# A two-layer hybrid trunk: most of the adaLN product summed on VectorE, TensorE left with its column products

## The chip, the cores and the metric

The kernel runs on one core of one Trainium2 chip. The metric is the device time of one execution in microseconds (us). All data are float32.

## The reference, cut to what matters

```python
cond = jax.nn.silu(c)                         # c: (1, 1024)
for l in range(2):
    mod = cond @ w_ada[l] + b_ada[l]          # w_ada: (2, 1024, 6144)
    sh_m, sc_m, gt_m, sh_f, sc_f, gt_f = split(mod, 6)
    h = rms(x, g_norm_mix[l]) * (1 + sc_m) + sh_m          # x: (1, 512, 1024)
    ... # projection, GLA, sparse attention and RWKV-7 branches, merged
    x = x + gt_m * (merged @ w_out[l])
    h2 = rms(x, g_norm_ffn[l]) * (1 + sc_f) + sh_f
    x = x + gt_f * peer(h2)                   # 8 heads x 16 experts a token, rows gathered from 16384
```

The change touches only how `mod` is computed. For each of the two layers it is a product of one row of 1024 numbers with a matrix of 1024 by 6144, 25 MB, so 50 MB are read once. All other results depend on it: the first four groups of layer 0 are the shift and scale of the first norm, groups 4 to 11 the rest of layer 0, groups 12 to 23 layer 1.

## The kernel before, in words

The 512 tokens are worked on in two halves of 256; two layers times two halves are four laps, 0 to 3. A lap is the whole mixer of a layer for one half (RWKV-7 projections, its chunk recurrence, GLA, sparse attention, the merge, the output projection), then the routing that picks the experts. The experts of lap e, 256 gathers of 1 MB each by POOL (L1965), one dot product each on VectorE (L1546), a small chain on ScalarE (L1117 to L1121) and four products each on TensorE (L625), run during lap e+1, and those of lap 3 at the end alone. Between laps 1 to 3 and their experts the work is interleaved by hand.

**Tables.** `STEPS` holds, for PE, ACT and DVE and each lap, a string of digits. Each call of `place()` in the stream of an engine reads one digit and issues so many steps of the side work (`expert_steps`, in lap 0 `ada_steps`) right there, in program order. An engine never runs ahead of its order: a step that waits holds everything behind it.

**adaLN before.** `w_ada` is cut into 24 groups of 512 columns (`ADA` = 12 a layer), each in two blocks (kh = 0, 1) of 4 x 128 rows, 1 MB, loaded by POOL (L1971) into the six `row` buffers that the gathers use later (`RING` = 6; block b waits on `ada_used` of block b - 6). Per group n, `ada_strips` multiplies the four row slices of each block with the spread condition (`condb`), 8 products of 128x32 by 128x512, into four strips of 32 partitions of one PSUM bank (L637); ScalarE copies the bank to `a_sum[n % 2]` (L1183 for groups 0 to 3, L1128 for the others); `ada_columns` (L642) multiplies four 128x128 pieces of it with a column of `sc` that adds the four strips, and so turns the 512 numbers into four columns over the partitions. VectorE adds `b_ada` (L1626, L1564). Groups 0 to 3 stand ahead of lap 0's first norm; groups 4 to 23 are steps in the tables of lap 0.

**Lap 0 on VectorE around it.** In order: the bias of groups 0 to 3 (L1626), the first norm (L1616, 8 tiles, with a place ahead of it and one in its middle), 14 mixes of projection tiles (L1643, L1645), among them the decay sums (L1657 to L1674), then the keys' scaling (L1684), L1690, L1692, L1696, L1703, L1705 and L1707, whose end raises `rk_ready`. TensorE's recurrence waits for that signal: its first products are L760, then L767 to L861, five stages a unit of (tile, half of the heads), four units, each begun five stages after the one before. The sums of `mu` (L693 after the recurrence) and the rest of the lap follow.

Of the kernel before, what the change touches and what calls it, by code (L numbers as in the profile page):

```python
# [256 lines left out]
DIGITS = "0123456789abcdefghijklmnopqrstuvwxyzABCDEFGHIJKLMNOPQRSTUVWXYZ"  # L257
STEPS = {
    "PE": (
        "00000000000201100000023100302100000010010000001200022101010000105001000001000110000100000001",  # L260
        "100000000000012030300d02041100220600020020400601000195019003002001002100000001000000101000000010002000000010002000000"
        "000300000000000000201000130000000000002001200000000130010003000000000010000010000011001000000000001030000000003000000"
        "000000002001000000002000010000001000020000001000000000200200200000020000024100140000000010130121000000322000001230200"
        "000000000220100400000030100040000001200101111000020010001301110110030100110100110101001101010011011000000100000030000"
        "0060100100020003000001110012000110001020100000000005001",
        "100048051110102101002200010100140101113052000200002a0000f000000301001100100000000001000000110000000030000000210100100"
        "000000000000000000020000200020000000000000013000000030000000050000000001000030100000000100000100000021000000001010000"
        "000020000000001001010002000000000010000100100000100000001011000000201122003100000100000000160100111010201010011202012"
        "000000000001310001000200000600142000100010000100002010011020003100004110000013010100000100101000230000000000000010101"
        "5000000000000010200300001000001101100101020000003201100000300120010200111100000001",  # L270
        "00020000020010011001200000001000000002040004000015302050f300a00002000100030000000000000020002000002000000100010100000"
        "001100200001000000200000120000000010101000000000000000100000000000101000001201000000001002000000020000010000000101200"
        "000000001000101030200001000001000000010000001010000000010100100100301000010002000100000005022000020200010040110211003"
        "000100000000000200200010100000000000011100100021001020200000220041010012100110001000100014000250011100000020113000400"
        "0000120002000001300000200101100010006030001010010111000004000100000040010001000010020000000010104000000200000001",
    ),
    "ACT": (
        "00000001000100104000000000110000100001010100100000000000203001",
        "200000000030j00010043001202430000276000010004158000004902112120120320120213000541001200202103120102002112011113002003"
        "000020062430400101510101021410000310221101001000031001012000060002030101110202000202010202012301310101030002001010011"  # L280
        "100100311000104",
        "210b07100043001000020001100310c001500010000101020300a4073211111421110120010230412102101223001120013000213001050000030"
        "30101000a030041102011101001311020230124001200100003120006000000351010010103000110101020010310000200023000000011001400"
        "0210004101201200400004",
        "021000000030012000111001000000117000010000223000030084o20131230112410040000300101113200310002312004012111011043001000"
        "001000008131000321411001200110400100000010012000000000000520004060200010140002010300010623061000001050004100011001002"
        "00020233040010000013050200000200100000000000020002201011000001",
    ),
    "DVE": (
        "00000000000000000010000000000000000000000000000000000000000000000000000000000000000000000000000001",  # L290
        "100739091091060465514100000000c80000110001020100110003011101001100101010100110100000212002011010000001001200013101120"
        "300010001002200010001002001100210011025001403600030207501000320130001801120000000100000240000300000110101001010001010"
        "01000110100002010100010010010001010011010001000110011007003a0510100010001",
        "10p320412010003099202120003000110325500301010000040210001200101010100101001000000311011100201101000000300111020010120"
        "1120100000110110000110002002002101010017010110070110030a10021111120001001c0204050000000001001000220000220102001003000"
        "0000000201000002010000000001201012002a400001000600020213112001",
        "4102300030111001010611101000120182101100430070000032m0000000010221000201000010000110011120112010010010000001000001140"
        "001201001010000001000023004020101010010321237000100108004022050000000501000000000101230320000000002000200101001000010"
        "00001030000011120000000002000000330011000010401003010100043g30010400002000140003000205030001",
    ),  # L300
}

# [25 lines left out]
def trunk(nc, fixed, cols, consts, x_t, w_ada, w_in, w_small, w_uq, w_iq, w_mac, w_mb, w_out, w_pq, uv, out):  # L328
    ctx = ExitStack()
    with ctx:  # L330
# [162 lines left out]
        routed, soft_in, soft_out = sem("routed"), sem("soft_in"), sem("soft_out")  # L493
        ada_landed = [sem(f"ada_landed{i}") for i in range(RING)]
        ada_used = [sem(f"ada_used{i}") for i in range(RING)]
        ad_filled, ad_copied, mod_filled, mod_taken = sem("ad_filled"), sem("ad_copied"), sem("mod_filled"), sem("mod_taken")
        const_set, cond_ready, cond_spread = sem("const_set"), sem("cond_ready"), sem("cond_spread")
        rstd_ready, scaled = sem("rstd_ready"), sem("scaled")
        end_squares, end_sum, end_rstd, end_out = sem("final_squares"), sem("final_sum"), sem("final_rstd"), sem("final_out")
# [82 lines left out]
        def _(pe):  # L582
# [54 lines left out]
                        last = mm(ps[32 * k:32 * k + 32, :], condb[:, 4 * kh + k, :], w[:, k, :], start=(kh == 0), stop=(kh == 1))  # L637
                    last.then_inc(done if kh else ada_used[b % RING], 1)

            def ada_columns(ps, n):  # L640
                for j in range(4):
                    last = mm(ps[:, j:j + 1], a_sum[n % 2][:, j * P:(j + 1) * P], sc[:, 4:5], start=True, stop=True)  # L642
                    if j == 0:
                        last.then_inc(ada_used[(2 * n + 1) % RING], 1)
                return last

            def ada_steps():
                for n in range(ADA_FIRST, L * ADA + 1):
                    pe.wait_ge(ad_copied, n)
                    if n < L * ADA:  # L650
                        ada_strips(acc_ps[0], n, ad_filled)
                        yield True
                    if n > ADA_FIRST:
                        if n - 1 == ADA:
                            pe.wait_ge(mod_taken, 1)
                        ada_columns(acc_ps[1][:, 4 * n - 4:4 * n], n - 1).then_inc(mod_filled, 1)
                        yield True

            pe.wait_ge(loaded, 16 * 5)
            for lap in range(LAPS):  # L660
# [55 lines left out]
                if lap == 0:  # L716
                    pe.wait_ge(cond_spread, 1)
                    for n in range(ADA_FIRST + 1):
                        if n < ADA_FIRST:
                            ada_strips(opened("ad", n), n, filled("ad", n))  # L720
                        if n:
                            ps = opened("mod", n - 1)
                            pe.wait_ge(ad_copied, n)
                            ada_columns(ps, n - 1).then_inc(filled("mod", n - 1), 1)

                w = v3(arrive("rw3")[:, 0:2048], 8)
                for i in range(2):
# [351 lines left out]
        def _(act):  # L1079
# [42 lines left out]
                    yield True  # L1122
                unit_copy(UNITS * e + UNITS - 1)

            def ada_steps():
                for n in range(ADA_FIRST, L * ADA):
                    act.wait_ge(ad_filled, n - ADA_FIRST + 1)
                    A(a_sum[n % 2], acc_ps[0][:, :], ACT.Copy)  # L1128
                    act.drain().then_inc(ad_copied, 1)
                    yield True  # L1130

            act.wait_ge(loaded, 16 * 5)
            act.wait_ge(const_set, 1)
            A(cond[:], fix[:, 0:KD], ACT.Silu)
# [1 line left out]
            for lap in range(LAPS):  # L1136
                l, h = lap // 2, lap % 2
                hs = half_of(h)
                modc = modc_all[:, 48 * l:48 * l + 48]
                turns = Turns(expert_steps(lap - 1) if lap else ada_steps(), STEPS["ACT"][lap])  # L1140

                def cl(name, i=0, n=1):
                    o = l * NCOL + COLS[name] + i
# [282 lines left out]
        def _(dve):  # L1426
# [600 lines left out]
```

## Time and profile before

| | us |
|---|---|
| median of 3 runs | 4078.35 (4077.44 to 4078.89) |
| the profiled execution, its time | 4096.53 |
| its span, first to last instruction | 4094.5 |
| busy in the span: TensorE products | 3004.4 |
| VectorE | 2476.3 |
| ScalarE | 1631.2 |
| lap 0, until the first gathered rows are multiplied | about 657 |

The table is read from the top: the profiled execution took 18 us more than the median, so a difference is formed inside it and then added to the median. The share of busy time is a mean over four laps and a tail with different limits; the rows below are of stretches.

### The profile page before, as it was taken

To read this page: it belongs to the slowest core of one execution; us is meant where nothing else is said; L and a number is where in the kernel's file an instruction comes from. 1 tells how busy PE (TensorE), PEld (TensorE's weight loads), DVE (VectorE), ACT (ScalarE), POOL (GpSimd) and SP (SyncE) were. 2 spreads that over 40 slices of the span, in tenths; PEclk is the share of its full clock that TensorE was granted. 3 is DMA by queue.
4 is the path that set the end of the run, shared out by engine and by line. 5 is a ranking of instruction groups with operands and counts; after the bars stand their busy time and mean duration, and the time that the engine had idled before them with its cause. 6 is when DMAs were issued, how large, how long until landed. Compare 5 with 4: busy or idle time off the path is not lost.

```text
span 4094.5 us, 63355 instructions
## 1 busy us (share of the span) xinstructions
PE 3004.4 (73%) x22136; PEld 1869.3 (46%) x22136; DVE 2476.3 (60%) x6188; ACT 1631.2 (40%) x4715; POOL 1167.0 (29%) x1076
## 2 busy tenths in 40 slices
PE   7989987657889895758788887557988894444444
PEld 4676874324545573425546565225555561001001
DVE  1432319986457728986555538986468549955444
ACT  2214113553454523553464424533553533333333
POOL 2100002343333301343333311333323312443332
PEclk8879998768789996867889998678989996555555
DMA  9702346999999955999999976889999976999997
GB/s 355 265 2 98 119 134 253 395 367 356 347 370 407 359 208 214 381 366 346 362 376 391 371 285 230 334 344 355 387 363 385 383 298 270 398 402 421 421 420 316
DMA packets 235294, 1315.56 MB, mean 321 GB/s; under 512 B 21216, under 2 KB 35168, under 8 KB 103904
## 3 DMA queue, kind: packets, MB, share of 16 engines
q0 software_dynamic: 160512, 1124.14, 69.3%
q1 hardware_dynamic: 74464, 187.38, 12.7%
q8 instruction: 175, 2.87, 0.3%
q14 instruction: 143, 1.17, 0.1%
HBM read 1309.34 MB, written 2.10 MB: 320 GB/s over the span
## 4 chain that ended last, share of the span: by engine, by line
PE 39%; DVE 21%; DMA 21%; ACT 7%; issue 7%; DVEq 2%; ACTq 1%; POOL 1%; another core or an unknown queue 0%; POOLq 0%; SPq 0%
DMA row<-uv,e_idx 19%; DVE row L1546 8%; PE bank L693 8%; PE bank L707 7%; PE bank L625 6%; PE bank L960 4%; PE bank L1026 3%; DVE reg L1443 2%; PE bank L797 1%; DVE reg L1438 1%; PE bank L879 1%; ACT e_diag L1121 1%; ACT e_wg L1119 1%; PE bank L637 1%; DVE reg L1448 1%
## 5 line engine op out<-in xcount | busy, mean ns | idle before, releaser
L1965 POOL DMA_INDIRECT row<-uv,e_idx x1024 | 1130.8, 1104 | 2755.2 <-PE bank L625 1872.0
L1546 DVE CUSTOM_DVE_ANT_0 row<-row,e_rep 128x1024 f32<-128x1024 f32 x1024 | 1239.8, 1225 | 760.6 <-DMA row<-uv,e_idx 699.3
L625 PE MATMUL bank<-row,e_diag 128*32 128x256 f32 x8192 | 836.1, 505 | 805.9 <-ACT e_diag L1121 769.2
L625 PEld LDWEIGHTS bank<-row,e_diag 128*32 128x32 f32 x8192 | 204.3, 125 | 1349.6 <-ACT e_diag L1121 1058.1
L1117 ACT ACTIVATE e_ge<-e_dot 128x1 f32<-128x1 f32 x1024 | 205.6, 201 | 1271.1 <-DVE e_dot L1546 1186.5
L707 PE MATMUL bank<-hT,weights 128*128 128x256 f32 (+2 forms) x2176 | 530.3, 401 | 33.1 <-ACT hT L1189 23.6
L707 PEld LDWEIGHTS bank<-hT,weights 128*128 128x128 f32 (+2 forms) x2176 | 414.7, 195 | 150.8 <-issue 43.4
L693 PE MATMUL bank<-hT,weights 128*128 128x256 f32 x1536 | 359.8, 386 | 2.2 <-ACTq L1379 2.0
L1121 ACT ACTIVATE e_diag<-mask,e_wg 128x32 f32<-128x32 f32 x1024 | 329.2, 321 | 74.0 <-issue 3.8
L1119 ACT ACTIVATE e_wg<-e_gate,e_ge 128x1 f32<-128x1 f32 x1024 | 301.5, 294 | 73.8 <-issue 3.5
L693 PEld LDWEIGHTS bank<-hT,weights 128*128 128x128 f32 x1536 | 289.7, 192 | 64.0 <-issue 23.4
L960 PE MATMUL bank<-reg,weights 128*128 128x256 f32 x768 | 185.6, 385 | 1.8 <-DVE reg L1888 1.8
L960 PEld LDWEIGHTS bank<-reg,weights 128*128 128x128 f32 x768 | 144.2, 191 | 33.6 <-issue 12.3
L1438 DVE MAX8 reg<-reg 128x8 f32<-128x128 f32 (+1 forms) x384 | 97.7, 323 | 94.1 <-ACTq L1387 90.7
L797 PE MATMUL bank<-reg 64*64 64x64 f32 x2560 | 116.2, 252 | 16.4 <-ACTq L1263 14.1
L1888 DVE SCALAR_TENSOR_TENSOR reg<-reg,bank 128x256 f32<-128x256 f32 x96 | 40.3, 420 | 141.0 <-PE bank L960 120.0
L1026 PE MATMUL bank<-reg,weights 128*128 128x256 f32 x512 | 117.6, 389 | 8.5 <-DVEq L1893 7.7
L797 PEld LDWEIGHTS bank<-reg 64*64 64x64 f32 x2560 | 102.4, 162 | 45.9 <-ACTq L1263 23.4
L1160 ACT ACTIVATE reg<-bank 128x256 f32<-128x256 f32 (+3 forms) x128 | 49.4, 386 | 180.6 <-PE bank L707 154.3
L1443 DVE FIND_INDEX8 reg<-reg 128x8 uint32<-128x128 f32 (+1 forms) x384 | 118.8, 330 | 0.4 <-issue 0.3
L1347 ACT ACTIVATE reg<-bank 128x256 f32<-128x256 f32 x96 | 36.1, 376 | 194.6 <-PE bank L693 170.4
L1026 PEld LDWEIGHTS bank<-reg,weights 128*128 128x128 f32 x512 | 97.9, 194 | 28.3 <-DVEq L1893 8.9
(273 smaller groups left out, 3587.7 us busy)
## 6 DMA issues: line engine op xcount, KB each, us to landing
row<-w_ada POOLq DMA_DIRECT2D x48, 1024.0 KB, 9.8
weights<-w_mac SPq DMA_DIRECT2D x64, 768.0 KB
weights<-w_in SPq DMA_DIRECT2D x44, 1024.0 KB
weights<-w_mb SPq DMA_DIRECT2D x32, 768.0 KB
weights<-w_out SPq DMA_DIRECT2D x16, 1024.0 KB
weights<-w_pq SPq DMA_DIRECT2D x16, 1024.0 KB
row<-uv,e_idx POOLq DMA_INDIRECT x1024
weights<-w_in SPq DMA_DIRECT2D x8, 1056.0 KB
```

Source lines behind the costliest of these rows:

```text
L625: last = mm(acc_ps[g % 2][c * QT:(c + 1) * QT, 0:2 * P], e_diag[:, n % RING, :], row[n % RING][:, D + c * 2 * P:D + (c + 1) * 2 * P], star ...
L693: last = mm(ps[:, 0:n], a, b, start=(i == 0), stop=(i == len(parts) - 1))
L707: last = mm(ps[p0:p0 + m, 0:SH], w[:, k, j:j + m], hT[:, 4 * kh + k, :], start=(kh == 0 and k == 0), stop=(kh == 1 and k == 3))
L797: last = mm(ps[b, i * 64:(i + 1) * 64], a_[b, x, :], b_[b, x, :], start=True, stop=True)
L960: last = mm(ps[:, 0:SH], w[:, 8 + k, :], y[:, k, :], start=(k == 0), stop=(k == 3))
L1026: last = mm(ps[:, 0:SH], w[:, k, j * P:(j + 1) * P], m_o[:, 4 * kh + k, :], start=(kh == 0 and k == 0), stop=(kh == 1 and k == 3))
L1117: A(e_ge[:, r:r + 1], e_dot[:, r:r + 1], ACT.Gelu)
L1119: A(e_wg[:, r:r + 1], e_gate[:, j:j + 1], ACT.Copy, scale=e_ge[:, r:r + 1])
L1121: A(e_diag[:, r, :], mask, ACT.Copy, scale=e_wg[:, r:r + 1]).then_inc(diag_ready, 1)
L1443: V.max_index(places[:, g, 8 * r:8 * r + 8], vals[:, g, 8 * r:8 * r + 8], src[:, g, :])
L1546: V.tensor_tensor_reduce(row[r][:, 0:D], row[r][:, 0:D], e_rep[g % 2], 1.0, 0.0, ALU.mult, ALU.add, e_dot[:, r:r + 1]).then_inc(dots, 1)
L1965: pool.indirect_dma_start(row[r], None, uv, bass.IndirectOffsetOnAxis(ap=e_idx[:, j:j + 1], axis=0)).then_inc(rows_landed[r], 16)
```

## The change

Groups 0 to 3 stay as they are. Groups 4 to 23 lose their strips on TensorE and their copy on ScalarE. In their place VectorE multiplies the eight row slices of a group, 128x512 each, with one column of `cond` each and adds them up in `a_sum` (one TENSOR_SCALAR and seven SCALAR_TENSOR_TENSOR, each followed by a drain, since each reads what the one before wrote). A step of VectorE's table is now two such instructions, four steps a group, 80 in all, beside the two steps that take the finished modulation. TensorE's `ada_columns` sums over the 128 partitions with a column of ones; a step of its table is one group, 20 in all. The semaphore `ad_summed` leads from VectorE to TensorE; VectorE waits ahead of a group until TensorE has taken the group but one before, and ahead of a block until it has landed. A block's buffer is freed by VectorE's last read of it. ScalarE has no steps in lap 0 any more. The tables of laps 1 to 3 hold the same steps with many digits changed (for TensorE in lap 3 they place 275 steps in place of 278, and the rest follows at the end of the lap).

```diff
--- before.py
+++ after.py
@@ -257,46 +257,46 @@
 DIGITS = "0123456789abcdefghijklmnopqrstuvwxyzABCDEFGHIJKLMNOPQRSTUVWXYZ"
 STEPS = {
     "PE": (
-        "00000000000201100000023100302100000010010000001200022101010000105001000001000110000100000001",
...
+        "00000000000001010000010110100001000000000010000001000000000010009000001",
...
     "ACT": (
-        "00000001000100104000000000110000100001010100100000000000203001",
...
+        "",
...
     "DVE": (
-        "00000000000000000010000000000000000000000000000000000000000000000000000000000000000000000000000001",
...
+        "00022065001a0200000313002000000201100011020000266222006730000001",
...
@@ -493,7 +493,7 @@
         routed, soft_in, soft_out = sem("routed"), sem("soft_in"), sem("soft_out")
         ada_landed = [sem(f"ada_landed{i}") for i in range(RING)]
         ada_used = [sem(f"ada_used{i}") for i in range(RING)]
-        ad_filled, ad_copied, mod_filled, mod_taken = sem("ad_filled"), sem("ad_copied"), sem("mod_filled"), sem("mod_taken")
+        ad_copied, ad_summed, mod_filled, mod_taken = sem("ad_copied"), sem("ad_summed"), sem("mod_filled"), sem("mod_taken")
         const_set, cond_ready, cond_spread = sem("const_set"), sem("cond_ready"), sem("cond_spread")
         rstd_ready, scaled = sem("rstd_ready"), sem("scaled")
         end_squares, end_sum, end_rstd, end_out = sem("final_squares"), sem("final_sum"), sem("final_rstd"), sem("final_out")
@@ -637,24 +637,20 @@
                         last = mm(ps[32 * k:32 * k + 32, :], condb[:, 4 * kh + k, :], w[:, k, :], start=(kh == 0), stop=(kh == 1))
                     last.then_inc(done if kh else ada_used[b % RING], 1)
 
-            def ada_columns(ps, n):
+            def ada_columns(ps, n, rows):
                 for j in range(4):
-                    last = mm(ps[:, j:j + 1], a_sum[n % 2][:, j * P:(j + 1) * P], sc[:, 4:5], start=True, stop=True)
-                    if j == 0:
+                    last = mm(ps[:, j:j + 1], a_sum[n % 2][:, j * P:(j + 1) * P], rows, start=True, stop=True)
+                    if n < ADA_FIRST and j == 0:
                         last.then_inc(ada_used[(2 * n + 1) % RING], 1)
                 return last
 
             def ada_steps():
-                for n in range(ADA_FIRST, L * ADA + 1):
-                    pe.wait_ge(ad_copied, n)
-                    if n < L * ADA:
-                        ada_strips(acc_ps[0], n, ad_filled)
-                        yield True
-                    if n > ADA_FIRST:
-                        if n - 1 == ADA:
-                            pe.wait_ge(mod_taken, 1)
-                        ada_columns(acc_ps[1][:, 4 * n - 4:4 * n], n - 1).then_inc(mod_filled, 1)
-                        yield True
+                for n in range(ADA_FIRST, L * ADA):
+                    if n == ADA:
+                        pe.wait_ge(mod_taken, 1)
+                    pe.wait_ge(ad_summed, n - ADA_FIRST + 1)
+                    ada_columns(acc_ps[1][:, 4 * n:4 * n + 4], n, ones[:, 0:1]).then_inc(mod_filled, 1)
+                    yield True
 
             pe.wait_ge(loaded, 16 * 5)
             for lap in range(LAPS):
@@ -721,7 +717,7 @@
                         if n:
                             ps = opened("mod", n - 1)
                             pe.wait_ge(ad_copied, n)
-                            ada_columns(ps, n - 1).then_inc(filled("mod", n - 1), 1)
+                            ada_columns(ps, n - 1, sc[:, 4:5]).then_inc(filled("mod", n - 1), 1)
 
                 w = v3(arrive("rw3")[:, 0:2048], 8)
                 for i in range(2):
@@ -1122,13 +1118,6 @@
                     yield True
                 unit_copy(UNITS * e + UNITS - 1)
 
-            def ada_steps():
-                for n in range(ADA_FIRST, L * ADA):
-                    act.wait_ge(ad_filled, n - ADA_FIRST + 1)
-                    A(a_sum[n % 2], acc_ps[0][:, :], ACT.Copy)
-                    act.drain().then_inc(ad_copied, 1)
-                    yield True
-
             act.wait_ge(loaded, 16 * 5)
             act.wait_ge(const_set, 1)
             A(cond[:], fix[:, 0:KD], ACT.Silu)
@@ -1137,7 +1126,7 @@
                 l, h = lap // 2, lap % 2
                 hs = half_of(h)
                 modc = modc_all[:, 48 * l:48 * l + 48]
-                turns = Turns(expert_steps(lap - 1) if lap else ada_steps(), STEPS["ACT"][lap])
+                turns = Turns(expert_steps(lap - 1), STEPS["ACT"][lap]) if lap else Turns()
 
                 def cl(name, i=0, n=1):
                     o = l * NCOL + COLS[name] + i
@@ -1555,9 +1544,37 @@
                                        scalar=1.0, in1=cl_of(l, ("g_norm_mix", "g_norm_ffn")[w], 0, KD), op0=ALU.add, op1=ALU.mult)
                 dve.drain()
 
+            def ada_sum(n, kh, k0):
+                b, to = 2 * n + kh, a_sum[n % 2]
+                w = v3(row[b % RING], 4)
+                if kh == 0 and k0 == 0:
+                    if n < ADA_FIRST + 2:
+                        last = (0, "mod", n - 2)
+                        dve.wait_ge(B.filled(last), B.turn(last) + 1)
+                    else:
+                        dve.wait_ge(mod_filled, n - 1 - ADA_FIRST)
+                if k0 == 0:
+                    dve.wait_ge(ada_landed[b % RING], 16 * (b // RING + 1))
+                for k in (k0, k0 + 1):
+                    if kh == 0 and k == 0:
+                        V.tensor_scalar(to, w[:, 0, :], cond[:, 0:1], None, ALU.mult)
+                    else:
+                        last = V.scalar_tensor_tensor(out=to, in0=w[:, k, :], scalar=cond[:, 4 * kh + k:4 * kh + k + 1], in1=to, op0=ALU.mult, op1=ALU.add)
+                        if k == 3:
+                            last.then_inc(ada_used[b % RING], 1)
+                    if kh and k == 3:
+                        dve.drain().then_inc(ad_summed, 1)
+                    else:
+                        dve.drain()
+
             def ada_steps():
                 for l in range(L):
                     first = 0 if l else ADA_FIRST
+                    for g in range(first, ADA):
+                        for kh in range(2):
+                            for k0 in (0, 2):
+                                ada_sum(ADA * l + g, kh, k0)
+                                yield True
                     dve.wait_ge(mod_filled, ADA * (l + 1) - ADA_FIRST)
                     dve.sem_inc(passed, 1)
                     to = modc_all[:, 48 * l + 4 * first:48 * (l + 1)]
```

## Rows read from the trace of the kernel before

**Rows 1.** Stretches: us, PE, PEld, DVE, ACT, POOL busy (instructions), granted clock, DMA share, GB/s.
```profile
0.00:657.00 657.00, 567.21 (x3764) 435.66 (x3765) 201.59 (x617) 165.45 (x381) 40.20 (x57) 0.89 0.45 158
657.00:1530.00 873.00, 683.59 (x5190) 427.52 (x5190) 594.89 (x1391) 404.52 (x1145) 288.63 (x252) 0.83 0.91 354
1530.00:2430.00 900.00, 695.67 (x5326) 445.62 (x5325) 592.98 (x1504) 404.46 (x1167) 289.06 (x256) 0.83 0.89 349
2430.00:3390.00 960.00, 746.44 (x5636) 490.21 (x5634) 658.94 (x1678) 415.97 (x1200) 292.95 (x256) 0.86 0.85 331
3390.00:4094.50 704.50, 311.49 (x2224) 70.31 (x2224) 427.91 (x1000) 240.82 (x826) 256.12 (x256) 0.54 0.94 385
```

**Rows 2.** The chain that ended last, in order of time: start us, us, what.
```profile
125.53 1.85 PE bank L637 x16
...
135.38 1.85 PE bank L637 x16
...
162.55 5.86 DMA row<-w_ada
168.45 1.71 PE bank L637 x8
170.16 2.00 PE bank L760 x4
...
179.14 3.48 PE bank L637 x16
...
185.56 3.31 PE bank L637 x16
...
197.20 1.07 PE bank L760 x7
...
224.74 1.07 PE bank L760 x7
```

**Rows 3.** Groups of lap 0: line engine op, xcount, busy us, mean ns, idle before.
```profile
L637 PE MATMUL bank<-row,e_rep 128*32 128x512 f32 x384 | 59.9, 737 | 15.4 <-DMA row<-w_ada 11.7 <-ACTq L1129 2.4 <-issue 1.3
...
L642 PE MATMUL bank<-sc,e_rep 128*128 128x1 f32 x192 | 27.6, 265 | 0.0
```

**Rows 4.** Groups of VectorE over the whole span, same columns.
```profile
L1863 DVE SCALAR_TENSOR_TENSOR reg<-reg 128x512 f32<-128x512 f32 x6 | 4.5, 748 | 0.2
...
L1861 DVE TENSOR_SCALAR reg<-reg 128x512 f32<-128x512 f32 x2 | 1.0, 513 | 0.1
...
L1878 DVE TENSOR_SCALAR reg<-reg 128x512 f32<-128x512 f32 x2 | 0.9, 428 | 0.2
```

**Rows 5.** VectorE in order of time: start us, us, what, idle before it.
```profile
41.24 0.16 DVE L1626 TENSOR_TENSOR modc<-bank,allcols 128x4 f32<-128x4 f32 x1 [10.16 <-PE bank L642]
...
43.48 3.25 DVE L1616 SCALAR_TENSOR_TENSOR hT<-xT,gains,rstd 128x256 f32<-128x256 f32 x8
65.50 0.43 DVE L1643 TENSOR_TENSOR reg<-reg 128x256 f32<-128x256 f32 x1 [18.77 <-ACTq L1209]
...
93.63 0.43 DVE L1643 TENSOR_TENSOR reg<-reg 128x256 f32<-128x256 f32 x1 [23.69 <-ACTq L1209]
...
158.44 1.22 DVE L1690 SCALAR_TENSOR_TENSOR reg<-reg 128x1024 f32<-128x1024 f32 x1
...
166.06 1.22 DVE L1707 TENSOR_TENSOR reg<-reg 128x1024 f32<-128x1024 f32 x1
...
172.20 0.69 DVE L1728 TENSOR_TENSOR reg<-bank,con 128x512 f32<-128x512 f32 x1 [4.18 <-PE bank L760]
```

**Rows 6.** Two dependent sums of 512 in a row, lap 1, VectorE in order of time.
```profile
1265.06 1.59 DVE L1863 SCALAR_TENSOR_TENSOR reg<-reg 128x512 f32<-128x512 f32 x2
```

**Rows 7.** The stretch before rk_ready, columns as in rows 1.
```profile
41.30:168.00 126.70, 116.62 (x672) 72.31 (x672) 36.95 (x83) 35.97 (x80) 25.72 (x35) 0.90 0.95 352
```

**Rows 8.** Stretches around the start of the recurrence, columns as in rows 1.
```profile
158.00:170.00 12.00, 9.94 (x64) 3.27 (x64) 8.38 (x13) 3.55 (x5) 2.97 (x4) 0.81 0.94 344
170.00:187.00 17.00, 16.34 (x102) 9.76 (x102) 5.47 (x11) 2.45 (x5) 0.75 (x1) 0.60 0.49 185
```

More of the change, by code:

```diff
@@ L259 @@
     "PE": (
-        "00000000000201100000023100302100000010010000001200022101010000105001000001000110000100000001",
-        "100000000000012030300d02041100220600020020400601000195019003002001002100000001000000101000000010002000000010002000000"
-        "000300000000000000201000130000000000002001200000000130010003000000000010000010000011001000000000001030000000003000000"
-        "000000002001000000002000010000001000020000001000000000200200200000020000024100140000000010130121000000322000001230200"
@@ L264 @@
[L264 to L273, printed above, removed]
@@ L274 @@
-        "000100000000000200200010100000000000011100100021001020200000220041010012100110001000100014000250011100000020113000400"
-        "0000120002000001300000200101100010006030001010010111000004000100000040010001000010020000000010104000000200000001",
+        "00000000000001010000010110100001000000000010000001000000000010009000001",
+        "10000000000002112012077201130022060002002010540d500000008003002001002100000001000000100010000010002000000010002000000"
+        "000300000000000000201000120100000000011002100000000400100003000000000000010010000011010000000001010020000000003000000"
@@ new lines @@
+        "000000020001000000001101000000010000200000000100000000110200200000020000040000008000000100130121000000403000001230200"
+        "000000000103010400000000001501100001200111101000200011011020100102030100110100110011010010101011011000000010000001200"
+        "0060101000110003000001100202000110001010020000000050001",
+        "100b0105021010210111020010001203010111130600020021090000f000000122000100100000000001000000000000002030000000120100001"
+        "000000000001100000000000200020000000000000120010000301000003100000000000100030100000000100000100000001200000001010000"
@@ new lines @@
+        "010100000001000001010011000000000010000100100000100000001011000000201122004100000000000000160101010101020101011200212"
+        "000000000000320000104001003000241000100010100000002011020100050001002000001402000100001000101000030001000000000400000"
+        "5000000000000010120200001000004000000110020000012000202000300030001021011010000001",
+        "00002000020010011001200000001000000000207001100016005130p000003001000100003000000000000011002000000020000100001001000"
+        "000100030001000000200000120000000001200000000000000000010000000000101000002101000000000000003000200000100000010030000"
@@ L276 @@
+        "000000001000300031000001001000000000000100001010000000100100101000301000010000120000000005040000022000003100030013000"
+        "001003000000000301000002000000000000011100100050000010200010210200040002200002100010000050000160020100000001240021000"
+        "0100004010000001030000020020000110006030010001001111000004000100000110300100000010020000000001020000001000101",
     ),
     "ACT": (
-        "00000001000100104000000000110000100001010100100000000000203001",
-        "200000000030j00010043001202430000276000010004158000004902112120120320120213000541001200202103120102002112011113002003"
@@ L280 @@
[L280 to L285, printed above, removed]
@@ L286 @@
-        "001000008131000321411001200110400100000010012000000000000520004060200010140002010300010623061000001050004100011001002"
-        "00020233040010000013050200000200100000000000020002201011000001",
+        "",
+        "200000000030b3223301020120243000040b0000100050490000220b0112120121220230010210631001200210203120111002113001111002000"
+        "100060064611011011410101021410000200421101000004001001100102122010103101110110200301010202003121202103010011001010101"
+        "100130100204",
@@ new lines @@
+        "120b07100043000100020001100310802206001000010203015027073211110341020120010230412102101232002020012100213001021023021"
+        "000020006340131103020001001230020050124002200001021100511000030013012010000040110100021021200000201040000000020006000"
+        "10000130210214300000111",
+        "0300000000300120002010010000001152000100002230000300h0j20131230112500130000300102103200400002312004012111011008000000"
+        "000010009211200121500100120110301100000020001100000020000310600410101024000000000060010902070000001420000400010101011"
@@ L288 @@
+        "0000402400032000005030000400010000010000000000120004000100100001",
     ),
     "DVE": (
-        "00000000000000000010000000000000000000000000000000000000000000000000000000000000000000000000000001",
-        "100739091091060465514100000000c80000110001020100110003011101001100101010100110100000212002011010000001001200013101120"
-        "300010001002200010001002001100210011025001403600030207501000320130001801120000000100000240000300000110101001010001010"
-        "01000110100002010100010010010001010011010001000110011007003a0510100010001",
@@ L294 @@
[L294 to L298, printed above, removed]
@@ L299 @@
-        "00001030000011120000000002000000330011000010401003010100043g30010400002000140003000205030001",
+        "00022065001a0200000313002000000201100011020000266222006730000001",
+        "100554438810070735600500000000j10000110001020100110011021101002000101010100110100002012001111010000001002100013101120"
+        "300010010002200010001001100200210101025001138030000039300000440110010207120000000001007010000000020000030001010001010"
+        "01000110100001010100200010010010010011001001000110011007004933000021",
@@ new lines @@
+        "01p503121100030729200320003000204020a00201010000040210001200101010100101000010002200111102001101000000300111020010120"
+        "1120100000011110000110002101002101010014030102701010020b110300140000010a300201300005000000000041010030000021010022000"
+        "0000000003000002010000000001201120002a410020022000110240112001",
+        "2304000040111001010611002000023036400000600271060040e0000000010221000201000010000110011310021010010010000000100001122"
+        "001201001010000001000022113020101010014200500200033106350002032000000006000000011000220006000001000100000002210000100"
@@ L300 @@
+        "000401000000112000000000110000002000510000101050020100100528904010010000040102121002050120001",
     ),
```

## Prediction

> **What bounds the kernel now.** I read the stretches of time first [rows 1]. Lap 0, to 657 us, has TensorE busy for 567 of them and DMA at a share of 0.45: it is set by TensorE. Laps 1 to 3 have DMA at 0.91, 0.89 and 0.85 with no engine full, the tail 0.94: they are set by the gathers and by how evenly the tables let them run. All adaLN work lies in lap 0, so that is where the change has its arithmetic; in the laps behind, it changes only the tables.
>
> Then I read the chain that ended last through the first 200 us [rows 2]. It runs over TensorE, and the strips (L637) stand on it again and again with about 1.85 us a group, sometimes with a landing of `w_ada` before them. The groups of instructions give the totals: 59.9 us for the strips of 24 groups, 2.5 us each, and 27.6 us for the column products, 1.15 us each [rows 3]. Taken alone this promises some 20 x 1.9 = 38 us. The reader should not stop there: TensorE's chain in this stretch leads to one signal, `rk_ready`, which VectorE raises after L1707 [rows 5]. What VectorE has to do before it is the question.
>
> **VectorE's new work.** The operation exists in the kernel already: L1863 is a SCALAR_TENSOR_TENSOR of 128x512 from SBUF with a pointer scalar and itself as second input, 748 ns [rows 4]. Two in a row, the second reading what the first wrote, take 1.59 us [rows 6], so start to start is 1.59 - 0.75 = 0.84 us. TENSOR_SCALAR of this shape takes 513 or 428 ns [rows 4]; with the same 0.09 us behind it I take 0.60. A group is 0.60 + 7 x 0.84 = 6.5 us, a step 1.62 us, twenty groups 130 us.
>
> **Where the table puts it.** Reading the new table of VectorE for lap 0 digit by digit against the order of its places: 4 steps stand ahead of the first norm, 6 in its middle, 5 before the first mix, 1 and 10 before the second and third, and so on; 78 of the 82 stand ahead of `rk_ready`, 33 of them in the last 9 us of the old order, from the place ahead of L1690 (158.44) to L1707's end at 167.3 [rows 5]. Of the 78 one takes the modulation of layer 0 (about 1 us), 77 are sums: 19 groups and one step, 19 x 6.5 + 1.4 = 125 us.
>
> The stretch from 41.3 us, when VectorE has taken group 2, to 168 is 126.7 us long and VectorE is busy in it for 36.95 [rows 7]. The sum is 36.95 + about 4 for the drains behind some 60 of the 83 instructions (0.07 us each, as from 65.50 + 0.43 to the next start) + 125 + 1 = 167 us without any waiting. So `rk_ready` can't come before 41.3 + 167 = 208 us; now it comes at 167.3. That is 41 us later.
>
> Does VectorE wait in between as well? Walking its order with these prices: groups 4 to 6 want their blocks from 41 us on, at the time at which they land now; it reaches the first mix at about 70 us instead of 65.5, the third at about 90 instead of 93.6, and since its own uses free the buffers evenly and TensorE, without strips, runs ahead of it, nothing later in the walk is late for it. DMA is at 0.95 until 168 [rows 7] and needs about 2.7 us for a block at its pace, VectorE 3.25, so landings keep up. I add nothing in the middle and up to 12 us for the range.
>
> **From rk_ready on.** Now TensorE begins L760 at 170.1, 2.8 us behind `rk_ready`, as a strip waited for its landing (5.86 us on the chain) [rows 2]. In the changed order nine column steps stand at that place, done long before for all but the last; L760 starts with the signal. So it starts 41 - 3 = 38 us later. Three more steps of VectorE (4.9 us) stand between `rk_ready` and L1728. L1728 waits for L760 for 4.18 us now [rows 5], so they are covered but for 1 us. Strips of groups 22 and 23 (3.48 and 3.31 us at the low clock) and four column products leave the first unit of the recurrence [rows 2]. But this unit takes 27.0 us from 170.16 to 197.20, and the next, which has no adaLN in it, 27.5 to 224.74 [rows 2]. The first has less interleaved with it, so it can shrink; I take 6 us, with bounds of 0 and 9. ScalarE's 20 copies end nowhere on the path.
>
> Behind the recurrence lap 0 is as it was, so the shift goes on to the routing, the first gather and the end. The sum is +38 + 1 - 6 = **+33 us**: 4096.5 + 33 = 4130 us in the profiled execution's own time, and 4078 + 33 = **4111 us** for the median.
>
> The clock costs nothing extra by my reckoning. Around 158 us TensorE waits for a few us, and the granted clock is 0.81 and then 0.60 of 2.4 GHz until 187, thus mostly the lower of its two levels, 1.2 GHz [rows 8]. In the changed kernel it waits far longer, but the start of the recurrence is at the low level already. The Trainium skill (TensorE: Matmul & The Clock Gate, What's actually happening) has the clock fall to 1.2 GHz when the engine is idle, and the trace agrees, with 0.60.
>
> **The tables of laps 1 to 3.** They hold the same steps in other places; the counts run apart by at most 17 steps and mostly by fewer than 5. No row prices this. What the deal is worth is seen from the laps: 354, 349 and 331 GB/s in laps 1, 2 and 3 [rows 1]. I take 0, with 15 us to either side for the range.
>
> **Rivals.** First, *the new tables pace the gathers better*, and the kernel ends faster. Lap 3 moves its 960 x 331 MB/ms = 318 MB at 331 GB/s; at lap 1's 354 it would need 898 us, 62 less. Then the time is 4111 - 62 = 4049. It decides once the laps behind gain more than 41 us together. For it: the laps are unequal, so there is room. Against it: nothing in the new digits is of another kind than in the old. Second, *they pace them worse*: lap 1 at lap 3's rate needs 873 x 354 / 331 = 934 us, 61 more, the half of which gives 4141.
>
> Third, *VectorE waits inside its order*, on top of its work, for landings or for TensorE's column steps (the landing of a block takes the six buffers' round trip, and a wait holds everything behind it). Each of the five groups before the third mix could lose one landing, 5.86 us at most as on the chain [rows 2]; half of that is 15 us: 4126.
>
> Fourth, *the sums fit into VectorE's idle time*, 126.7 - 36.95 = 90 us [rows 7]. At 0.52 us an instruction, the price of the nearest TENSOR_SCALAR of this width with its drain [rows 4], 154 instructions are 80 us; `rk_ready` stays where it is and only the 3 + 6 us above are won: 4069. The row of the very operation (748 ns) speaks against it.
>
> The Trainium skill has a rule that comes near to this one (VectorE: DVE Perf Modes, The TRN2 errata): an SBUF-to-SBUF operation costs 58 cycles plus one for each element, at 0.96 GHz, which is 594 ns for 512 elements. By it the sum would be 154 x 0.594 = 91 us and the whole change about nothing, 4078. The trace has 748 ns for this operation and its value is used.
>
> **How the numbers follow.** The forecast with its own range of 4090 to 4132 gets 0.60; the bounds are the recurrence's 0 to 9 us, 0.75 in place of 0.84 us an instruction (14 us less), and the tables' 15. Waiting inside the order gets 0.13, worse pacing 0.09, better pacing 0.12, sums that fit 0.06. The range is 4082 to 4150: it leaves out most of better pacing and of the sums that fit, and the end of worse pacing. A difference within 0.2% (8 us) is what a measurement of this kernel can't tell from no change. Faster by more: better pacing and most of the sums that fit, 0.13; within: the low end of the forecast and the near ends of those two, 0.11; slower: 0.76.
>
> **What would show it.** Right: L760 of the first unit starts at 205 to 215 us, VectorE's busy share between 41 us and there is above 0.9, TensorE's wait ahead of L760 is tens of us long and ends with VectorE; a SCALAR_TENSOR_TENSOR of the sums takes 0.75 us; the first unit takes 18 to 27 us; the first gathered rows are multiplied at about 690. Wrong: waits of VectorE on `w_ada` of more than some 10 us (third rival), sums of 0.5 to 0.6 us (fourth), or the four stretches behind lap 0 longer or shorter by more than 15 us together (first and second).

## The result, and the profile after

| | before, us | after, us |
|---|---|---|
| median | 4078.02 (4 runs) | 4116.51 (4105.24 to 4121.17, 4 runs) |
| profiled execution, its span | 4094.5 | 4114.5 |
| TensorE busy | 3004.4 | 2934.0 |
| VectorE busy | 2476.3 | 2588.8 |

The ratio is 1.009, with an interval of 1.0066 to 1.0113: slower, by 37 us by the ratio and 38.5 by the medians. 4111 was forecast. Timed again beside the experiments, it came to 1.0094 (1.0056 to 1.0131); 17 runs of the kernel before had a median of 4079.88 and lay between 4063.9 and 4090.8. So the first trace of before, with its 4096.5, lies above all of them, and the 20 us between the two first traces are less than the medians show. Where that lies is found below.

VectorE of the kernel after in order of time, from group 2's bias to the first products' mask; it answers to [rows 5] (start us, us, what, idle before):

```profile
41.27 0.16 DVE L1643 TENSOR_TENSOR modc<-bank,allcols 128x4 f32<-128x4 f32 x1 [9.73 <-PE bank L642]
42.70 0.49 DVE L1560 TENSOR_SCALAR e_rep<-row,cond 128x512 f32<-128x512 f32 x1 [1.27 <-DMA row<-w_ada]
43.28 2.40 DVE L1562 SCALAR_TENSOR_TENSOR e_rep<-row,cond,e_rep 128x512 f32<-128x512 f32 x3
...
150.11 1.23 DVE L1707 SCALAR_TENSOR_TENSOR reg<-reg 128x1024 f32<-128x1024 f32 x1 [0.26 <-issue]
151.26 3.22 DVE L1562 SCALAR_TENSOR_TENSOR e_rep<-row,cond,e_rep 128x512 f32<-128x512 f32 x4
154.69 0.48 DVE L1560 TENSOR_SCALAR e_rep<-row,cond 128x512 f32<-128x512 f32 x1 [0.21 <-issue]
155.25 5.72 DVE L1562 SCALAR_TENSOR_TENSOR e_rep<-row,cond,e_rep 128x512 f32<-128x512 f32 x7
161.10 1.22 DVE L1709 TENSOR_TENSOR reg<-reg 128x1024 f32<-128x1024 f32 x1
...
206.90 1.23 DVE L1724 TENSOR_TENSOR reg<-reg 128x1024 f32<-128x1024 f32 x1
208.24 4.90 DVE L1562 SCALAR_TENSOR_TENSOR e_rep<-row,cond,e_rep 128x512 f32<-128x512 f32 x6
213.41 0.48 DVE L1735 MEMSET reg<- 64x512 f32 x1 [0.27 <-issue]
213.90 1.52 DVE L1745 TENSOR_TENSOR reg<-bank,con 128x512 f32<-128x512 f32 x2
```

L1724 is the old L1707, L1707 the old L1690. What took 9 us from 158.44 to 167.3 before [rows 5] now takes 58, from 150.11 to 208.1, with sums between nearly all of its instructions. The engine hardly ever waits: it is busy for 146.5 of the 166.9 us from 41.3 to 208.2, a share of 0.88, and more than half of the rest is the 0.08 us behind each sum. Its longest waits behind group 2's bias and up to 208 us, in total, times, longest, are these, beside the sums' group (busy us, mean ns):

```profile
DVE e_rep L1560 <- issue: 2.8, 14, 0.2
DVE e_rep L1560 <- DMA row<-w_ada: 1.3, 1, 1.3
DVE e_rep L1562 <- issue: 0.9, 2, 0.5
```
```profile
L1562 DVE SCALAR_TENSOR_TENSOR e_rep<-row,cond,e_rep 128x512 f32<-128x512 f32 x140 | 105.2, 751 | 11.4 <-issue 0.9
...
L1560 DVE TENSOR_SCALAR e_rep<-row,cond 128x512 f32<-128x512 f32 x20 | 9.7, 485 | 4.3 <-issue 2.8 <-DMA row<-w_ada 1.3 <-PE bank L642 0.2
```

TensorE in the same stretch waits for VectorE (L756 is the old L760):

```profile
161.07 1.86 PE L642 MATMUL bank<-con,e_rep 128*128 128x1 f32 x8 [4.62 <-DVEq L1566]
168.92 1.86 PE L642 MATMUL bank<-con,e_rep 128*128 128x1 f32 x8 [5.98 <-DVEq L1566]
...
208.21 3.95 PE L756 MATMUL bank<-reg 64*128 64x256 f32 x16 [0.94 <-DVEq L1725]
213.24 1.05 PE L642 MATMUL bank<-con,e_rep 128*128 128x1 f32 x8 [1.09 <-DVEq L1566]
```

Each column product waits for its group's sums (L1566), and L756 stands behind them in TensorE's order, until VectorE's signal behind L1724. The stretches, cut at the first gathered rows of each lap (columns as in [rows 1]), first of after, then of before with the same cuts:

```profile
0.00:681.00 681.00, 523.95 (x3447) 432.00 (x3448) 317.18 (x779) 154.84 (x364) 41.44 (x57) 0.85 0.45 153
681.00:1606.00 925.00, 709.77 (x5415) 453.75 (x5413) 630.65 (x1561) 423.87 (x1180) 283.32 (x256) 0.84 0.87 340
1606.00:2519.00 913.00, 697.79 (x5346) 449.05 (x5346) 594.35 (x1507) 413.13 (x1180) 285.93 (x257) 0.84 0.89 345
2519.00:3431.00 912.00, 699.57 (x5418) 449.97 (x5418) 634.80 (x1568) 400.68 (x1167) 287.15 (x258) 0.86 0.88 344
```
```profile
658.00:1589.00 931.00, 725.72 (x5415) 462.70 (x5413) 631.32 (x1561) 422.27 (x1178) 292.17 (x256) 0.83 0.87 338
1589.00:2500.00 911.00, 701.12 (x5346) 449.72 (x5346) 595.12 (x1508) 411.17 (x1178) 289.03 (x257) 0.83 0.89 346
2500.00:3409.00 909.00, 706.13 (x5418) 455.50 (x5418) 635.83 (x1569) 398.52 (x1165) 294.46 (x258) 0.85 0.88 344
```

Lap 0 is 23 us longer; laps 1 to 3 changed by -6, +2 and +3 us, and the tail by -2.

### The profile page after: what moved, and what is told of

Its sections match the earlier page's. It is cut to its first block, busy times and chain, and to the rows that moved or that the text cites. A ratio compares the mean times of both kernels' runs of the same rounds, so it can differ in the third digit from the quotient of the medians.

```text
span 4114.5 us, 63008 instructions
## 1 busy us (share of the span) xinstructions
PE 2934.0 (71%) x21816; PEld 1849.6 (45%) x21816; DVE 2588.8 (63%) x6348; ACT 1625.5 (40%) x4701; POOL 1144.8 (28%) x1076
## 4 chain that ended last, share of the span: by engine, by line
PE 35%; DVE 27%; DMA 20%; ACT 7%; issue 6%; DVEq 3%; ACTq 1%; POOL 1%; another core or an unknown queue 1%; POOLq 0%; SPq 0%
DMA row<-uv,e_idx 19%; DVE row L1535 9%; PE bank L689 7%; PE bank L703 7%; PE bank L625 5%; PE bank L956 3%; PE bank L1022 3%; DVE e_rep L1562 2%; DVE reg L1432 2%; DVE reg L1427 2%; PE bank L793 1%; ACT e_diag L1117 1%; PE bank L875 1%; ACT e_wg L1115 1%; DVE reg L1437 1%
## 5 line engine op out<-in xcount | busy, mean ns | idle before, releaser
L1982 POOL DMA_INDIRECT row<-uv,e_idx x1024 | 1108.3, 1082 | 2780.5 <-PE bank L625 1903.2
L956 PEld LDWEIGHTS bank<-reg,weights 128*128 128x128 f32 x768 | 145.2, 192 | 34.9 <-issue 9.9
L1432 DVE FIND_INDEX8 reg<-reg 128x8 uint32<-128x128 f32 (+1 forms) x384 | 118.7, 329 | 0.3 <-issue 0.3
L1562 DVE SCALAR_TENSOR_TENSOR e_rep<-row,cond,e_rep 128x512 f32<-128x512 f32 x140 | 105.2, 751 | 11.4 <-issue 0.9
```

What stands on the lines that cost most here:

```text
L956: last = mm(ps[:, 0:SH], w[:, 8 + k, :], y[:, k, :], start=(k == 0), stop=(k == 3))
L1432: V.max_index(places[:, g, 8 * r:8 * r + 8], vals[:, g, 8 * r:8 * r + 8], src[:, g, :])
L1982: pool.indirect_dma_start(row[r], None, uv, bass.IndirectOffsetOnAxis(ap=e_idx[:, j:j + 1], axis=0)).then_inc(rows_landed[r], 16)
```

## The experiments

The theory is that the place of the sums in VectorE's order, ahead of `rk_ready`, costs the time. Against it stand the tables of laps 1 to 3, waits inside the order, and the clock.

**The old tables in laps 1 to 3.** The tables of PE, ACT and DVE for laps 1 to 3 are those of before; lap 0 is that of the changed kernel. The start of VectorE's table for lap 1:

```diff
-        "100554438810070735600500000000j10000110001...
+        "100739091091060465514100000000c80000110001...
...
```

> The changed kernel with the old tables in laps 1 to 3; lap 0 is that of the changed kernel. Theory (VectorE's sums stand ahead of rk_ready and hold it, the tables of laps 1 to 3 are worth nothing): within 10 us of the changed kernel's 4116, first gathered rows at about 681 us. Rival (the new tables of laps 1 to 3 pace the gathers worse): back at about 4078 plus what lap 0 costs if anything, under 4100.

Measured: 4121.25 us (4110.27 to 4127.51), 1.0102 of before (1.0084 to 1.012), first gathered rows at 679.7. The tables of laps 1 to 3 give and take nothing that can be measured; the first two rivals of the prediction fall.

**Half the width.**

```diff
-                        V.tensor_scalar(to, w[:, 0, :], cond[:, 0:1], None, ALU.mult)
+                        V.tensor_scalar(to[:, 0:256], w[:, 0, 0:256], cond[:, 0:1], None, ALU.mult)
...
-                        last = V.scalar_tensor_tensor(out=to, in0=w[:, k, :], scalar=cond[:, 4 * kh + k:4 * kh + k + 1], in1=to, op0=ALU.mult, op1=ALU.add)
+                        last = V.scalar_tensor_tensor(out=to[:, 0:256], in0=w[:, k, 0:256], scalar=cond[:, 4 * kh + k:4 * kh + k + 1], in1=to[:, 0:256], op0=ALU.mult, op1=ALU.add)
```

> The changed kernel with each of the 160 sums of groups 4 to 23 done over 256 of the 512 columns (half the modulation is left out); same instructions, order, waits and loads. Theory: a sum takes 485 ns in place of 748, so the 154 in front of rk_ready take 154 x 0.26 = 41 us less; the first product of the recurrence (L756) starts at about 168 us in place of 208, and the time is about 4076, as long as nothing else is late by then. Rival (landings or TensorE's column steps hold VectorE): L756 moves by less than 15 us, time above 4100.

Measured: 4088.85 us (4081.26 to 4097.07), about 28 less than after; L756 at 174.9.

```profile
L1562 DVE SCALAR_TENSOR_TENSOR e_rep<-row,cond,e_rep 128x256 f32<-128x256 f32 x140 | 67.8, 484 | 13.8 <-DMA row<-w_ada 2.4 <-issue 0.9
```
```profile
41.30:174.90 133.60, 89.22 (x417) 77.41 (x417) 108.25 (x236) 26.13 (x63) 26.57 (x36) 0.74 0.98 364
```

The first fence is the group of the sums, the second the stretch before L756. A sum takes the 484 ns foretold, and VectorE is busy for 108 us in place of 146. But L756 moves by 33 us and not by 41: DMA is at 0.98 here, and VectorE waits 4.4 us for landings and 2.1 for TensorE. The time is 13 us above the 4076 foretold, 7 of them at L756. The direction and most of the size are the theory's; where the sums are that short, landings begin to count.

**The last 37 steps moved behind the recurrence.** Only VectorE's and TensorE's tables of lap 0 change; here VectorE's.

```diff
-        "00022065001a0200000313002000000201100011020000266222006730000001",
+        "00022065001a02000003130020000002011000110200000000000000000000000000000000000000000000000000000000000000000000000000000000000000000000000000000000000000000000000000000900000000c00007000000000030000000000000001001001001001001",
```

> The changed kernel with the 33 steps of VectorE that stand between the keys' scaling and rk_ready, and the 4 behind them, moved into its waits after the recurrence of lap 0, TensorE's column steps with them. Nothing is left out. Theory: rk_ready comes 33 x 1.62 = 53 us earlier, L756 at about 155 us, time 4116 - 50 = 4066; TensorE has nothing to do with the strips any more, so this lies below the kernel before too. Rival (the sums cost the same wherever they stand, or lap 0 behind the recurrence has no room for them): 4100 or more.

Measured: 4070.63 us (4067.56 to 4086.53), 0.9988 of before (0.9972 to 1.0004): 46 less than after. L756 starts at 153.35:

```profile
153.35 3.94 PE L756 MATMUL bank<-reg 64*128 64x256 f32 x16 [7.27 <-DVEq L1725]
...
171.36 2.10 PE L756 MATMUL bank<-reg 64*128 64x256 f32 x16
```

155 was foretold for L756 and 4066 for the time. That it would also beat the kernel before is not shown, as the interval includes 1.

L756 moved by 55 us and the time by 46. The stretch from the end of the recurrence to the first gathered rows shows where part of the gain goes back. Here it is in after, in this kernel, and in the kernel of "The place without the engine" below (columns as in [rows 1]):

```profile
322.30:681.00 358.70, 319.84 (x1487) 262.34 (x1488) 113.76 (x405) 100.06 (x231) 4.89 (x5) 0.94 0.36 113
258.40:629.30 370.90, 332.35 (x1560) 273.56 (x1560) 166.08 (x482) 100.06 (x231) 13.88 (x17) 0.93 0.43 143
264.00:655.10 391.10, 349.88 (x1760) 274.24 (x1760) 114.49 (x409) 106.69 (x242) 17.56 (x22) 0.95 0.45 150
```

With nothing late this stretch takes 358 to 361 us in both traces of before, both of after and with half the width. With 37 late steps it takes 371: VectorE is busy for 52 us more, but TensorE for only 12.5 more, mostly the column products of nine groups (8.8 us), and the stretch grows by 12.2. So the late sums themselves cost nothing that can be seen; what comes with them on TensorE, which is busy for 0.9 of this stretch, does. This is read from the traces; no run moves the sums without their column products.

**28 steps ahead of rk_ready, 54 behind it.**

```diff
-        "00022065001a0200000313002000000201100011020000266222006730000001",
+        "00000005030500000005000020101010300000002000000000000000000000000000000000000000000000000000000000000000000000000000000000000000000000000000000000000000000000000000000900000000c000070000000000400000000000000010010010010010010010010010010010010010010010010000000000000000000003020001",
```

> Goes further: 28 steps of VectorE ahead of rk_ready, each where it waited, none ahead of the first norm, 54 after the recurrence (in the waits for L1806, L1811, L1815 and L1831 and one beside each pick of the sparse attention). Theory: rk_ready at 130 to 145 us, set by TensorE's projections; time 4040 to 4055. Rival (the late sums push the picks and merges): L756 as said, but the first gathered rows later than in the kernel with the 33 steps moved.

Measured: **4051.1 us** (4046.84 to 4058.07), 0.9932 of before (0.9915 to 0.995), 65 less than after. L756 at 128.5, a little earlier than foretold, first gathered rows at 615.8. VectorE beside the merges of this kernel shows where the late sums go:

```profile
371.10 1.58 DVE L1562 SCALAR_TENSOR_TENSOR e_rep<-row,cond,e_rep 128x512 f32<-128x512 f32 x2
374.16 0.42 DVE L1905 SCALAR_TENSOR_TENSOR reg<-reg,bank 128x256 f32<-128x256 f32 x1 [1.48 <-PE bank L956]
```

Two sums fill a wait for TensorE's branch product, and 1.48 us of the wait are left. Behind the recurrence this kernel needs 373 us, about 14 more than after, with TensorE busy for 14 more (13 groups' column products are 13.5 us of that). This version computes all that the reference asks for and beats both kernels.

**18 ahead, 64 behind.**

```diff
-        "00022065001a0200000313002000000201100011020000266222006730000001",
+        "00000005030500000005000000000000000000000000000000000000000000000000000000000000000000000000000000000000000000000000000000000000000000000000000000000000000000000000000a00000000g000070000000000800000000000000010010010010010010010010010010010010010010010010000000000000000000003020101",
```

> As the kernel with 28 steps ahead of rk_ready, with 18 there and 64 after. Theory: the ten steps cost VectorE 16 us there and its last stretch before rk_ready has no idle time, so rk_ready comes earlier until TensorE's projections set it, L756 at 114 to 122 us, time 4037 to 4045. Rival (TensorE and ScalarE already set it at 128): no change from 4051.

Measured: L756 at 121.2 us, as foretold, but 4051.81 us (4043.9 to 4065.97), the same as with 28 and above the 4037 to 4045 of the theory. The 7 us at L756 can't be told in the time; its own trace had the first gathered rows 8 us earlier, at 607.6. VectorE waits for ScalarE again ahead of the mixes:

```profile
102.18 0.43 DVE L1660 TENSOR_TENSOR reg<-reg 128x256 f32<-128x256 f32 x1 [3.60 <-ACTq L1198]
...
112.11 1.43 DVE L1701 TENSOR_TENSOR reg<-reg 128x256 f32<-128x256 f32 x4 [3.20 <-ACT reg L1158]
```

So VectorE's queue is no longer full; the projections and ScalarE set `rk_ready`.

**The place without the engine.** The kernel before, with groups 13 to 23 (strips, copies, column products, still on TensorE and ScalarE) beside the merges. Of TensorE's table only the old line is shown; VectorE's changes in the place of the step that takes layer 1's modulation.

```diff
-        "00000000000201100000023100302100000010010000001200022101010000105001000001000110000100000001",
...
-        "00000001000100104000000000110000100001010100100000000000203001",
+        "000000010001001040000000001100000000000000000000000000000000000000000000000000000000000000000000000000000000000000000000000000000000000000000000000000000000000000000000000011010101010101010101",
```

> The kernel before, with strips, copies and column products of groups 12 to 23 moved out of the stretch ahead of the recurrence, groups 13 to 23 into the merges of the sparse attention, eleven groups one beside each merge. Nothing goes to VectorE. Theory: L760 starts at 140 to 148 us in place of 170, but TensorE sets the merges too, and 11 groups x 2.9 us (strips 1.9, columns 1.0) come back there, so the time stays within 10 us of 4080. Rival (the gain of the kernel with 54 late sums comes from the place alone, not from the engine): about 4050.

Measured: 4082.86 us (4071.65 to 4087.13), 1.0011 of before (0.9991 to 1.003). L760 starts at 152.4, 18 us earlier (22 to 30 were foretold), and the time does not move. TensorE is busy for all 60 of the 60 us from 420 to 480 in this trace, as in the first one of the kernel before, and behind the recurrence this kernel takes 391 us in place of 359 to 361, with TensorE busy for 30 us more than in after (last line of the fence in the experiment with 37 steps moved). So the 28 us that the spread version wins against before need both, VectorE as the engine and a place where it is idle.

**Both kernels once more.**

> The kernel before once more, for a second trace. The first had 4096.5 us against a median of 4078 to 4080 and its recurrence ran at a granted clock of 0.71 to 0.81. If the clock of the recurrence is what varies from execution to execution, this trace has another one there, and units of 23.6 us in place of 27.4 where it is 0.93.

> The changed kernel once more: theory, L756 again at 208 us within 1, since VectorE's order sets it and not the clock; time 4105 to 4121. Rival (TensorE's clock or landings set it): L756 moves by several us.

Measured: before 4067.01 us; after 4122.66 us (4115.16 to 4127.64), L756 at 207.69. After lies 2 us above the 4105 to 4121 foretold. The start of the recurrence repeats within 0.6 us in after and within 1.2 us in before (170.1, 171.2). The recurrence does not. These are its four units in the second trace of before, then of after:

```profile
171.20:191.00 19.80, 18.04 (x266) 13.32 (x262) 8.94 (x20) 3.81 (x8) 0.75 (x1) 1.00 0.43 160
191.00:220.00 29.00, 24.90 (x362) 22.02 (x358) 13.00 (x33) 4.75 (x13) 0.00 (x0) 0.71 0.01 2
220.00:243.70 23.70, 19.14 (x363) 17.02 (x359) 12.44 (x29) 4.75 (x13) 0.00 (x0) 0.93 0.01 2
243.70:282.20 38.50, 30.25 (x522) 25.99 (x518) 15.50 (x36) 7.48 (x21) 0.00 (x0) 0.91 0.01 2
```
```profile
207.70:229.60 21.90, 14.35 (x206) 12.20 (x206) 14.56 (x31) 2.02 (x5) 0.00 (x0) 0.68 0.00 1
229.60:256.80 27.20, 22.43 (x361) 19.77 (x358) 12.43 (x29) 4.76 (x13) 0.00 (x0) 0.81 0.01 2
256.80:286.50 29.70, 25.58 (x361) 22.85 (x358) 12.38 (x29) 4.76 (x13) 0.00 (x0) 0.66 0.01 2
286.50:326.40 39.90, 32.38 (x523) 27.99 (x518) 15.32 (x35) 7.49 (x21) 0.00 (x0) 0.84 0.01 2
```

A unit of the same work takes 23.7 us at a granted clock of 0.93, 27.2 at 0.81 and 29.7 at 0.66. In all the recurrence took 127.5 us (0.75) and 111.0 (0.88) in the two traces of before, 114.1 (0.79) and 118.7 (0.76) in those of after. The first pair of traces thus has a long recurrence of before beside a shorter one of after, which takes 13 us off their difference; the second pair has +8. With L756 at +37 to +38 in both pairs, lap 0 comes to +23 and +47. The traces as a whole differ by 20 and 59 us, and the medians lie between. Of the 59, 12 lie behind lap 0; there all ten traces take 3424 to 3441 us, whatever the kernel.

## Why the prediction came out as it did

**VectorE's work ahead of rk_ready: right.** 208 us were worked out; L1724 ended at 208.1 and L756 began at 208.21. The price of the sum came from the same operation elsewhere, 748 ns, and was 751 here; TENSOR_SCALAR was 485, between the two rows. Eight in a row take 6.5 us from the start of one group to the next (81.45 to 87.94), as worked out. At 256 elements a sum took 484 ns. The 58 cycles and one for each element of the Trainium skill (VectorE: DVE Perf Modes, The TRN2 errata) give an estimate of 594 ns here. The trace does not agree: the 140 instances took 741 to 754 ns, and the outcome of no change that would follow did not come.

**No waits in between: right.** 1.3 us for landings, 0.2 for TensorE, about 4 for issue. The third rival falls, and the fourth with the price of the sum. Two figures on the way were off without harm. A block of 1 MB takes 3.0 us at the 352 GB/s of [rows 7], not 2.7, still less than VectorE's 3.25; with half the width, where VectorE is faster than that, landings do hold it. And the busy share was to be above 0.9 and is 0.88, as the pauses behind the sums are not busy. TensorE's wait for VectorE is not one long wait ahead of L756, which is 0.94 us, but ten, from 140 us on, of some 51 us together.

**L760 3 us closer to the signal: right.** It starts with it.

**Three steps behind rk_ready "covered but for 1 us": mis-sized.** The cover of 4.18 us was counted from a L760 that was 2.8 us late, and these 2.8 us had already been booked as a gain. Now the mask L1745 starts 5.7 us behind L756; in the kernel with 28 steps, which has none there, 2.1 us (L756 at 128.47, L1745 at 130.58), as before. The term is 3.6 us.

**Six us from the first unit: mis-sized too, and dependent on the clock.** With 37 steps moved, with neither strips nor VectorE's steps in it, this unit takes 18.1 us at a clock of 0.71, 9 less than the 27.0 of the first trace of before at the same clock. In the second trace of before it took 19.8 us at 1.00, with the same strips in it. So the strips were worth 9 us there and about 2 here, and no run shows the unit without them at 1.00.

**The sum: right in part by luck.** The unit of after holds the delay of 3.6 us too and takes 22.1 and 21.9 us. Against the first trace of before it is 5 us shorter, the +1 - 6 of the forecast, because two errors of about 3 us cancel; against the second it is 2 us longer. Up to the second unit the first pair is thus at 38 - 5 = +33, the forecast, and the second at 36.5 + 2 = +39. What follows was not in the forecast: the other three units, the same work in all, took 100 and 91 us in before and 92 and 97 in after, -8 and +6, and the rest of lap 0 -2 and +2. This gives the +23 and +47. The medians say +38.5 and +42.8. The range held them, but the point of +33 left out swings of this size.

**No price for the tables of laps 1 to 3: right**, and the premise of the first two rivals was an artefact. The stretches of [rows 1] were cut at round times. Lap 1's ends 59 us early and lap 3's begins 70 us early, at 2430 in place of 2500, and the ends of laps move little data (98 GB/s from 2430 to 2500). Cut at the first gathered rows, the laps of before run at 338, 346 and 344 GB/s, and there was no 62 us to win.

## What to carry to other kernels

Before work is given to an engine with idle time on average, count that engine's queue up to the signal that the next stage waits for: idle time behind the signal does not help, and an in-order engine can't lend it. The gain of taking work off a full engine is real (4051 against 4080 here), but only where the work lands in waits; moving it in time alone, on the same full engine, gave 1.001. Count also what the moved work leaves on the full engine: here a column product a group, about 1 us each. Cut the stretches of a trace at events of the program and not at round times, and take a second trace of the kernel before when its profiled time lies away from its median.

## What the runs showed of the hardware

What was unexpected is how much the granted clock moves one stage between executions of the same kernel: 127.5 and 111.0 us for the same recurrence. The first unit ran at 1.00 in the second trace of before, where TensorE had not waited since 159.2 us. In the first it had waited 1.70 us for a landing ahead of 168.45, with the same work around it, and the unit ran at 0.71. It ran at 0.68 in after and 0.72 in the kernel with 18 steps, where TensorE had only short column products with waits of 5 to 7 us between them, or had waited for 10.8 us. Between these waits the eight records of a column product took 1.87 us, against 1.05 in the second trace of before at 172.3 us. The Trainium skill (TensorE: Matmul & The Clock Gate, What's actually happening) has the clock follow how busy the engine has been; these rows agree, with 1.2 and 2.4 GHz as the two levels.

And between its last product ahead of the recurrence and the first one in it, TensorE waits 10.84 us for VectorE and ScalarE in both kernels whose projections set `rk_ready`, the one with 18 steps and the one with strips beside the merges. That tail is the next thing to shorten.
